# Squares of the first input pieces taken ahead on two engines, and the last output block summed on TensorE

## The diff under test

At the start the squares of a piece are split: channel tiles 0 to 3 on ScalarE, 4 to 7 on VectorE, into a buffer of its own for each piece. They are queued one to two pieces ahead of their sum, and the sum and the scaling of piece q stand after block q-1 of the first product instead of ahead of block 2q-1. A one-element Square on ScalarE is added ahead of everything. At the end the last two blocks of 128 positions become one of 256. For it the square of each channel tile goes from ScalarE straight to TensorE, which sums it into a bank that is held for this, one channel tile behind the product; VectorE multiplies each channel tile by its gain as it goes, and the factor of the norm is applied behind the last sum in three operations over 4, 2 and 2 channel tiles, each followed by its store.

```diff
--- before.py
+++ after.py
@@ -182,10 +182,12 @@
         wbuf = [wslot[i][:, :] for i in range(NSLOT)] + [wextra]
         sqb0 = y_sb[:, :, :].rearrange("p k t -> p (k t)")
 
-        state = {"bank": 0, "slot": 0, "sq": 0}
+        state = {"bank": 0, "slot": 0, "sq": 0, "held": -1}
 
         def next_bank():
             b = state["bank"]
+            if b == state["held"]:
+                b = (b + 1) % 8
             state["bank"] = (b + 1) % 8
             return b
 
@@ -276,21 +278,32 @@
                   reads=acck(a, o, n) + (("ones",),), writes=(("bank", b),))
             rstd_from(b, t0, n)
 
-        def first_norm(q):
+        def sqv(q):
+            return sqb0[:, q * 2048:(q + 1) * 2048].rearrange("p (k t) -> p k t", k=KD)
+
+        def sq_keys(q, h):
+            return (("sqb", q, h),) + tuple(("y", 2 * q + h, i) for i in range(PPP))
+
+        def sq_act(q):
+            t0 = q * PC
+            P.add("act", lambda e: e.activation(out=sqv(q)[:, 0:4, :], in_=x_sb[:, 0:4, t0:t0 + PC], func=AF.Square),
+                  reads=tuple(r for k in range(4) for r in xk(k, t0, PC)), writes=sq_keys(q, 0))
+
+        def sq_dve(q):
+            t0 = q * PC
+            P.add("dve", lambda e: e.tensor_tensor(out=sqv(q)[:, 4:8, :], in0=x_sb[:, 4:8, t0:t0 + PC], in1=x_sb[:, 4:8, t0:t0 + PC], op=ALU.mult),
+                  reads=tuple(r for k in range(4, 8) for r in xk(k, t0, PC)), writes=sq_keys(q, 1))
+
+        def sq_sum(q):
             b = next_bank()
-            t0 = q * PC
-            h0 = (q % 2) * 2048
-            sv = sqb0[:, h0:h0 + 2048].rearrange("p (k t) -> p k t", k=KD)
-            kk = tuple(("y", (q % 2) * 2 + i, j) for i in range(2) for j in range(PPP))
-            for k0 in (0, 4):
-                P.add("act", lambda e, k0=k0: e.activation(out=sv[:, k0:k0 + 4, :], in_=x_sb[:, k0:k0 + 4, t0:t0 + PC], func=AF.Square),
-                      reads=tuple(("x", k, i) for k in range(k0, k0 + 4) for i in pcs(t0, PC)), writes=(("sqb", q % 2, k0),) + kk)
-                for k in range(k0, k0 + 4):
-                    P.add("pe", lambda e, k=k: e.matmul(banks[b][:, 0:PC], lhsT=ones_bf[:, :], rhs=sv[:, k, :], start=(k == 0), stop=(k == KD - 1)),
-                          reads=(("sqb", q % 2, k0), ("onesb",)) + kk, writes=(("bank", b),))
-            rstd_from(b, t0, PC)
             for k in range(KD):
-                scale_h(0, k, t0, PC)
+                P.add("pe", lambda e, k=k: e.matmul(banks[b][:, 0:PC], lhsT=ones_bf[:, :], rhs=sqv(q)[:, k, :], start=(k == 0), stop=(k == KD - 1)),
+                      reads=sq_keys(q, k // 4) + (("onesb",),), writes=(("bank", b),))
+            rstd_from(b, q * PC, PC)
+
+        def first_scale(q):
+            for k in range(KD):
+                scale_h(0, k, q * PC, PC)
 
         def scale_h(l, k, t0, n):
             g = C_GN + l * 8 + k
@@ -306,7 +319,7 @@
                 out=x_sb[:, k, t0:t0 + n], in0=x_sb[:, k, t0:t0 + n], scalar=cst[:, g:g + 1], in1=rstd[:, h0:h0 + n], op0=ALU.mult, op1=ALU.mult),
                 reads=xk(k, t0, n) + rs_keys(t0, n) + (("cst",),), writes=xk(k, t0, n))
 
-        def out_block(s, dd, dmc, p, t0, n):
+        def out_block(s, dd, dmc, p, t0, n, square=True):
             W = wbuf[s].rearrange("p (d k c) -> p d k c", d=2, k=KI)
             b = next_bank()
             g0 = p * T + t0
@@ -315,7 +328,8 @@
                       reads=wk(s) + yk(k, t0, n), writes=(("bank", b),))
             P.add("dve", lambda e: e.tensor_tensor(out=x_sb[:, dmc, g0:g0 + n], in0=banks[b][:, 0:n], in1=x_sb[:, dmc, g0:g0 + n], op=ALU.add),
                   reads=(("bank", b),) + xk(dmc, g0, n), writes=xk(dmc, g0, n))
-            sum_sq(g0, n, dmc)
+            if square:
+                sum_sq(g0, n, dmc)
 
         def out_proj(base, p, bg):
             for dp in range(4):
@@ -330,15 +344,38 @@
         def out_proj_last(base, p):
             slots = []
             finish = []
-            for bi, (t0, n) in enumerate(((0, TB), (TB, PC), (TB + PC, PC // 2), (TB + PC + PC // 2, PC // 2))):
+            late = []
+            blocks = ((0, TB), (TB, PC), (TB + PC, PC))
+            for bi, (t0, n) in enumerate(blocks):
+                g0 = p * T + t0
+                final = bi == len(blocks) - 1
+                if final:
+                    bs = next_bank()
+                    state["held"] = bs
                 for dp in range(4):
                     if bi == 0:
                         slots.append(load_wtile(base + dp, slot=(NSLOT if dp == 3 else None)))
                     for dd in range(2):
-                        out_block(slots[dp], dd, 2 * dp + dd, p, t0, n)
-                        if finish and 2 * dp + dd > 2:
+                        k = 2 * dp + dd
+                        out_block(slots[dp], dd, k, p, t0, n, square=not final)
+                        while late:
+                            late.pop(0)()
+                        if final:
+                            i = state["sq"] % 2
+                            state["sq"] += 1
+                            P.add("act", lambda e, i=i, k=k, g0=g0, n=n: e.activation(out=acc[0][:, i * PC:i * PC + n].bitcast(F32R), in_=x_sb[:, k, g0:g0 + n], func=AF.Square),
+                                  reads=xk(k, g0, n), writes=acck(0, i * PC, n))
+
+                            def add_up(i=i, k=k, g0=g0, n=n):
+                                P.add("pe", lambda e: e.matmul(banks[bs][:, 0:n], lhsT=ones_f[:, :].bitcast(F32R), rhs=acc[0][:, i * PC:i * PC + n].bitcast(F32R), start=(k == 0), stop=(k == KD - 1)),
+                                      reads=acck(0, i * PC, n) + (("ones",),), writes=(("bank", bs),))
+                                P.add("dve", lambda e: e.tensor_scalar(out=x_sb[:, k, g0:g0 + n], in0=x_sb[:, k, g0:g0 + n], scalar1=cst[:, C_GF + k:C_GF + k + 1], scalar2=None, op0=ALU.mult),
+                                      reads=xk(k, g0, n) + (("cst",),), writes=xk(k, g0, n))
+                            late.append(add_up)
+                        if finish and k > 2:
                             finish.pop(0)()
-                g0 = p * T + t0
+                if final:
+                    break
                 finish = [(lambda g0=g0, n=n: make_rstd(g0, n))]
                 for k0 in (0, 2, 4, 6):
                     def fin(k0=k0, g0=g0, n=n):
@@ -346,23 +383,32 @@
                             scale_out(k, g0, n)
                         output_y(g0, n, k0, k0 + 2)
                     finish.append(fin)
-            for f in finish:
-                f()
-
-        def in_proj_a(l, base, p, hooks, pre=(), before=None):
+            assert not finish
+            while late:
+                late.pop(0)()
+            rstd_from(bs, g0, n)
+            h0 = g0 % T
+            for k0, k1 in ((0, 4), (4, 6), (6, 8)):
+                ks = tuple(r for k in range(k0, k1) for r in xk(k, g0, n))
+                P.add("dve", lambda e, k0=k0, k1=k1: e.tensor_tensor(
+                    out=x_sb[:, k0:k1, g0:g0 + n], in0=x_sb[:, k0:k1, g0:g0 + n], in1=rstd[:, h0:h0 + n].unsqueeze(1).broadcast_to([128, k1 - k0, n]), op=ALU.mult),
+                    reads=ks + rs_keys(g0, n), writes=ks)
+                output_y(g0, n, k0, k1)
+
+        def in_proj_a(l, base, p, hooks, pre=(), after=None):
             la = l // 2
             pre = list(pre)
             for nb in range(4):
                 s = pre.pop(0) if pre else load_wtile(base + nb, split=True)
                 W = wbuf[s].rearrange("p (k c) -> p k c", k=KD)
                 for tc in range(NTC):
-                    if before is not None:
-                        before(nb, tc)
                     b = next_bank()
                     for k in range(KD):
                         P.add("pe", lambda e, b=b, W=W, k=k, tc=tc: e.matmul(
                             banks[b][:, :], lhsT=hT[:, k, tc * 128:(tc + 1) * 128], rhs=W[:, k, :], start=(k == 0), stop=(k == KD - 1)),
                             reads=(("w", s, k // 4),) + hk(k, tc * 128, 128), writes=(("bank", b),))
+                    if after is not None:
+                        after(nb, tc)
                     col = tc * 4 + nb
                     ji = col % 2
                     P.add("act", lambda e, b=b, col=col, ji=ji: e.activation(out=junk[ji], in_=banks[b][:, :], func=AF.Square, accum_out=ssv[:, col:col + 1]),
@@ -479,6 +525,7 @@
         P.add("dve", lambda e: e.tensor_copy(out=ones_f[:, :].bitcast(F32R), in_=acc[0][:, 0:128]), reads=(("acc", 0, 0),), writes=(("ones",),))
         P.add("dve", lambda e: e.memset(ones_bf[:, :], 1.0), writes=(("onesb",),))
         P.add("dve", lambda e: e.memset(eps_t[:, :], EPS), writes=(("eps",),))
+        P.add("act", lambda e: e.activation(out=ssvs[:, 0:1], in_=eps_t[:, 0:1], func=AF.Square), reads=(("eps",),), writes=(("ssvs",),))
         P.add("dve", lambda e: e.memset(halo[:, :, :, :], 0.0), writes=tuple(("halo", lb, j) for lb in range(2) for j in range(KI)))
         input_x(0)
```

(21 more changed lines are left out.)

## What the kernel has to compute

```python
def rmsnorm(x, g):
    return x * lax.rsqrt(jnp.mean(x * x, axis=-1, keepdims=True) + 1e-6) * g

def mixer_a(h, w_in, v_norm_g, w_s, b_s, w_out):       # 1024 -> 3 x 2048 -> 1024
    u, v, z = jnp.split(h @ w_in, 3, axis=-1)
    v = rmsnorm(v, v_norm_g)
    mixed = tril(w_s) @ v + b_s                         # per chunk of 128 positions, 8 channel groups
    return (u * mixed * silu(z)) @ w_out

def mixer_b(h, w_in, w_conv, w_out):                   # 1024 -> 4 x 2048 -> 1024
    bg, cg, xs, z = jnp.split(h @ w_in, 4, axis=-1)
    return (bg * causal_conv3(cg * xs, w_conv) * silu(z)) @ w_out

for i in range(4):
    x = x + mixer[i % 2](rmsnorm(x, norm_g[i]), ...)
return rmsnorm(x, final_g)
```

## Baseline

| | before |
|---|---|
| time, median of 3 runs | 2098.56 us |
| the profiled execution's own time | 2096.88 us |
| its span (slowest core, core 0) | 2095.1 us |
| TensorE busy | 2034.4 us (97%) |
| VectorE busy | 1042.2 us (50%) |
| ScalarE busy | 644.4 us (31%) |
| TensorE busy in the first of 40 slices of 52 us | five tenths |
| TensorE busy in the last slice | seven tenths |

### Its profile

One profiled execution on the slowest core, in us unless ns is written; L12 is line 12 of the kernel. 1 busy time (PEld: TensorE's weight loads), 2 busy tenths in 40 slices (PEclk: granted clock), 3 DMA queues, 4 the chain that ended last, 5 costly groups with the idle time before them and its releaser, 6 DMA issues.

```text
span 2095.1 us, 28015 instructions; the slowest of 8 cores (2091.8 to 2095.1 us)
## 1 busy us (share of the span) xinstructions
PE 2034.4 (97%) x9844; PEld 951.6 (45%) x10036; DVE 1042.2 (50%) x1543; ACT 644.4 (31%) x1395; POOL 84.9 (4%) x164
## 2 busy tenths in 40 slices
PE   5999999999999999999999999999999999999997
PEld 2444444444444444444444444444444444444446
DVE  2176614664555554555614663166544556465545
ACT  4622163113333213332163114511133231323222
POOL 0000000000000000000000000000000000000000
PEclk9999999999999999999999999999999999999998
DMA  6834343343444334433443343343443344355442
GB/s 144 181 61 68 74 81 74 69 101 64 78 81 81 71 72 80 81 73 71 79 81 73 69 81 70 72 81 62 81 81 70 72 81 81 71 112 120 81 81 82
DMA packets 41593, 171.84 MB, mean 82 GB/s; under 512 B 3184, under 2 KB 20720, under 8 KB 24816
## 3 DMA queue, kind: packets, MB, share of 16 engines
q0 software_dynamic: 23040, 151.01, 39.4%
q1 hardware_dynamic: 18416, 19.03, 2.9%
HBM read 312.63 MB, written 8.39 MB: 153 GB/s over the span
## 4 chain that ended last, share of the span: by engine, by line
PE 94%; ACT 2%; issue 2%; DVE 2%; DMA 0%; DVEq 0%; ACTq 0%
PE bank L441 41%; PE bank L314 20%; PE bank L402 20%; PE bank L363 11%; PE bank L407 1%; ACT rstd L266 1%; DVE x_sb L305 0%; ACT L266 0%; ACT y_sb L286 0%; DMA x_sb<-x 0%; PE bank L289 0%; DVE wx L387 0%; ACT sq L255 0%; DVE x_sb L316 0%; ACT rstd L268 0%
## 5 line engine op out<-in xcount | busy, mean ns | idle before, releaser
L441 PE MATMUL bank<-hT,wslot 128*128 128x512 bf16 x4014 | 882.2, 379 | 9.2 <-ACT tm L448 4.4
L441 PEld LDWEIGHTS bank<-hT,wslot 128*128 128x128 bf16 x4096 | 399.9, 98 | 490.1 <-issue 9.7
L402 PE MATMUL bank<-hT,wslot 128*128 128x512 bf16 x1998 | 459.7, 380 | 2.6
L314 PE MATMUL bank<-y_sb,wslot 128*128 128x512 bf16 (+2 forms) x2137 | 430.0, 361 | 2.1
L314 PEld LDWEIGHTS bank<-y_sb,wslot 128*128 128x128 bf16 x2176 | 205.8, 98 | 223.3
L402 PEld LDWEIGHTS bank<-hT,wslot 128*128 128x128 bf16 x2048 | 195.5, 98 | 214.0 <-issue 2.5
L363 PE MATMUL bank<-wslot,hT 128*128 128x512 bf16 x1003 | 227.7, 385 | 3.2 <-DVE hT L298 1.8
L450 DVE TENSOR_TENSOR wx<-bank,tm 128x512 f32<-128x512 f32 x128 | 88.5, 691 | 246.5 <-PE bank L441 208.1
L410 ACT ACTIVATE tsz<-bank 128x512 f32<-128x512 f32 x128 | 76.4, 597 | 371.3 <-PE bank L402 364.5
L255 ACT ACTIVATE sq<-x_sb 128x512 f32<-128x512 f32 (+2 forms) x140 | 82.0, 585 | 318.5 <-DVE x_sb L316 318.4
L448 ACT ACTIVATE tm<-bank 128x512 f32<-128x512 f32 x128 | 76.3, 596 | 310.1 <-PE bank L441 310.1
(11 more groups left out here) (41 smaller groups left out, 860.7 us busy)
## 6 DMA issues: line engine op xcount, KB each, us to landing
wslot<-wt POOLq DMA_DIRECT2D x127, 1024.0 KB, 8.9
wslot<-wt POOLq DMA_DIRECT2D x32, 512.0 KB, 8.1
x_sb<-x SPq DMA_DIRECT2D x8, 1024.0 KB, 16.7
out<-x_sb SPq DMA_DIRECT2D x8, 512.0 KB, 3.6
out<-x_sb SPq DMA_DIRECT2D x12, 256.0 KB, 2.4
wsb_sb<-wsb SPq DMA_DIRECT2D x2, 1024.0 KB, 9.0
v_sb<-wt POOLq DMA_DIRECT2D x1, 1024.0 KB, 16.1
out<-x_sb SPq DMA_DIRECT2D x8, 128.0 KB, 1.8
```

Source lines behind the costliest of these rows:

```text
L314: P.add("pe", lambda e, k=k: e.matmul(banks[b][:, 0:n], lhsT=W[:, dd, k, :], rhs=y_sb[:, k, t0:t0 + n], start=(k == 0), stop=(k == KI - 1) ...
L402: P.add("pe", lambda e, bk=bk, W=W, jj=jj, m=m, k=k, t0=t0: e.matmul(banks[bk][:, :], lhsT=W[:, jj, m, k, :], rhs=hT[:, k, t0:t0 + TB], st ...
L441: P.add("pe", lambda e, bk=bk, W=W, m=m, k=k, t0=t0: e.matmul(banks[bk][:, :], lhsT=W[:, m, k, :], rhs=hT[:, k, t0:t0 + TB], start=(k == 0 ...
```

## Expected

The prediction took TensorE (97% busy) to bound the kernel. About 14.5 us from the start and about 3 us from the end made 17.5 us off 2098.56, given as 2080.5 us, range 2074 to 2088.

## On the chip

Change in run time: -0.52%.

The changed kernel took 2088.78 us, the kernel before 2097.38 us beside it (medians of 19 runs each). That is 8.6 us between the medians, where 17.5 us were forecast. The ratio is 0.9948, 95% interval 0.9932 to 0.9963; the two medians give 0.9959, which lies inside. The range of the changed kernel is 2086.18 to 2090.55 us (13 runs).

The account below looks back on a forecast made before the run.

Parts of the forecast that it names:

- a way to about 2100 us: Start and end: VectorE's squares of late pieces block scalings, TensorE stays at half clock, end stall grows; chance of slower 0.02.
- TensorE bounds, and what the start gains is kept: Whole kernel: TensorE is 97% busy and full after the start, so the start's gain of about 14.5 us lasts.
- The arrival of x: Start: piece 0 lands at 8.79 us and piece 2 has landed at 20.08 us.
- The scalings: Start, VectorE: 3.26 us a piece; piece 1 scaled at 22 to 25 us, next two at 26 to 30 and 30 to 33.
- The first product 2.6 us sooner: Start: early table load and squares on two engines begin the first product near 13.8 us instead of 16.43.
- The start's sum, 14.5 us: Start: the first product's last block ends near 38 us instead of 52.49, a gain of about 14.5 us.
- The end, 3 us: End: one stall of about 4.5 us, last product about 2084, end near 2092 instead of 2095; gain about 3 us.

## Looking back

### Why the forecast gain came out at half

The main cause: the fourth piece of x (piece 3, positions 768 to 1023) lands at 33.2 us, and the change made the start depend on it. TensorE, ScalarE and VectorE all have work on piece 3 standing ahead of work that does not need it, TensorE stands 5.72 us, then works 5.4 us at half clock (granted 0.50 and 0.51), and the first weight tile is done at 46.45 us instead of the forecast 38. With the second and third weight tiles asked for only when piece 3 had landed, at 26 us, and nothing else altered, the tile was done by 38.03 us on every core and the kernel took 2080.13 us instead of 2088.78; the forecast was 2080.5. With the loads untouched and only the work on piece 3 moved back by two blocks of the first product, it took 2084.41 us.

The measured 2088.78 us lies at the upper edge of the stated range (2074 to 2088), and a change within 1%, which had a chance of 0.71, is what came. Neither speaks for the forecast of the start: a late piece was in it only as a way to about 2100 us. The sum itself has a slip: 17.5 us off 2098.56 is 2081.06 us, not 2080.5.

Point by point:

- **TensorE bounds, and what the start gains is kept: right on the slowest core, not on all.** On core 0 the first weight tile is done 6.04 us sooner and the sum over the 512-position block near the end begins 6.00 us sooner, so the stretch between took 2002.5 us both times. On five of the other cores it took 2000.8 us before and 2002.5 after. TensorE waits about 2.14 us for VectorE near 190 us in both kernels; the sixteen matmuls behind that wait took 3.6 us on those five cores before, and 5.1 to 5.3 us on all eight in the changed kernel. So 1.7 us of the gain was lost there to the clock (granted 0.66 from 185 to 190 us on core 0 of the changed kernel, 1.00 from 185 to 195 on core 1 of the kernel before); why on these cores is open.
- **The arrival of x: the step that failed.** The forecast read GpSimd's row at 20.08 us, which waits for x, as the landing of piece 2, and took the rest to follow soon. The program numbers x by 128 positions and a piece has 256, so the keys that GpSimd waits for, numbers 2 and 3, are piece 1. In the changed kernel piece 1 lands at about 19.5 us, piece 2 at 22.7 and piece 3 at 33.2. In the kernel before no engine waited for pieces 2 or 3 (their squares came at 31.8 and 42.0 us), so no row showed a landing; it had to be taken from the order of the requests, and the key was misread.
- **The scalings: forecast for 22 to 25, 26 to 30 and 30 to 33 us; in the trace 23.92, and the next two together from 34.44 to 40.86.** VectorE ran at its forecast pace. Its square of piece 3 stood ahead of the scaling of piece 2 and waited 6.12 us. The forecast had named this, VectorE's squares of late pieces ahead of the scalings, as the way to no gain at all; it came for one piece, and together with TensorE's and ScalarE's work on that piece it took about half of the start's gain.
- **The first product 2.6 us sooner: right in size, without effect on when the first weight tile is done.** On core 0 it began at 14.14 us against 16.43, and counted from the landing of piece 0 the gain is 2.75 us. TensorE then stands 2.58 us for piece 1. Without the early table load the first product began 1.1 us later on the mean of the cores, the squares of pieces 1 and 3 still came at landing, and the first weight tile was done as long after them as with it.
- **The start's sum, 14.5 us: the mis-sized term.** On the mean of the eight cores the first weight tile was done at 51.8 us before, 44.0 in the changed kernel and 37.2 with piece 3 sooner. The last difference to before, 14.6 us, is the forecast term; the late arrival took 6.8 of it. Of these 6.8 us, 4.9 are the later square of piece 3 (31.5 us against 26.7) and 1.9 the slower work behind it (12.5 us to the end of the tile against 10.5). On core 0, the slowest, 6.04 of the 14.5 us came. How much of the start's gain the squares on two engines and the new order each give was not tried.
- **The end, 3 us: right on the slowest core, 2.2 us on the mean of the eight.** Core 0 gives 2.70 us. TensorE's wait for VectorE in the kernel before is 2.38 us in the matmul's own row; the forecast took 2.52 from its weight load's. One stall of 4.28 us was forecast as 4.5, an end near 2092 was forecast for an unchanged start, and 2086.4 + 6.0 is 2092.4. The last product did not come sooner (28.4 us from the 512-position sum, before 28.3). All the gain lies behind it: 9.0 us to the end instead of 11.9, as TensorE waits 1.07 us for the last squares and no longer 5.66. What each of the end's edits gives by itself was not tried.
- **How sure the end's gain is: smaller than the one core showed.** It was 0.9 to 2.6 us with the end's change alone, by how long TensorE stays at half clock behind its stall: on the worst core two groups of sixteen matmuls took 3.64 and 2.94 us, at full clock each takes 1.92.

Why piece 3 is late: it is asked for on SyncE's queue at 13.55 us, behind pieces 1 and 2, and from 20.00 us GpSimd asks for two more weight tiles (2 MB in bf16) beside it; with those held back it landed 7.0 us sooner on core 0. From 24 to 34 us the DMA engines were busy throughout (share 0.99 to 1.06). The Trainium skill ("DMA: Bandwidth & Descriptors", section "Issuing engines are not separate DMA queues") says that transfers started by different engines run on the same 16 DMA engines and interleave. The trace agrees: on core 0 piece 3 was under way for 19.65 us with the weights beside it, and for 12.9 us (13.23 to 26.16) with the weights held back.

### What to carry to other kernels

Work that is queued ahead of its need on an engine that runs in program order can turn a late transfer into a stall of that engine: queue it by the time its input lands, not by its number. A transfer that nobody waits for shows no landing in the timeline, so its landing in a changed order must be worked out from what it is issued behind and what it shares the DMA engines with, with the unit of every key checked. And an input that TensorE needs at 28 us should not compete with weights that it needs at 38.

### What the runs showed of the hardware that was not expected

- One transfer of 1 MB took 19.65 us from its request, behind two others of its queue and beside weights on another engine's queue, and 12.9 us with the weights held back. Piece 3 was first used at 30.3 to 33.3 us on the eight cores of one execution; with the weights held back the eight spans came to lie within 1.9 us (2075.6 to 2077.5), before that within 4.2 us (2082.2 to 2086.4).
- Behind the same idle time of 4.27 to 4.29 us, TensorE needed 28.3 to 29.9 us from the 512-position sum to its last product on the eight cores of one execution. Sixteen matmuls of 256 columns behind the stall took 3.13 to 3.64 us instead of 1.92, and the next sixteen 1.92 on four cores and 2.63 to 2.95 on the others; the granted clock behind the stall was 0.56 on core 0.
- A wait of about 2.14 us near 190 us, the same on every core of both kernels, was followed by sixteen matmuls of 512 columns in 3.6 us on five cores of the kernel before, and in 5.1 to 5.3 us on its other three and on all eight of the changed kernel.
